# One decoder step with product-key expert retrieval: choices of the sample tile over both partition halves, other rules for adding gathered rows, and moved units

**Profiler page.** The page is one execution under the profiler, slowest core; times in us unless marked ns, Lnnn a source line. Parts: engine busy times, 40 slices in busy tenths (PEclk is TensorE's granted clock), DMA queues, the critical chain, the costliest instruction groups (busy, mean ns, idle before and its releaser), DMA issues.

```text
span 1985.5 us, 20769 instructions
## 1 busy us (share of the span) xinstructions
PE 1451.5 (73%) x7188; PEld 1137.7 (57%) x7188; DVE 1333.5 (67%) x3005; ACT 1033.8 (52%) x2034; POOL 741.9 (37%) x582
## 2 busy tenths in 40 slices
PE   5899968787789888867777656655566665666665
PEld 3799967454455555545555545545455555555554
DVE  3540246999989788787866666676666667766544
ACT  2511026433485332233476666667666667667664
POOL 0000012353333444443444445544444434455562
PEclk8999979798899999988789866677767667677676
DMA  9776358899889999999999999999999999999996
GB/s 394 318 270 208 118 216 359 330 382 382 340 304 365 393 357 379 352 378 361 371 421 416 413 421 409 404 409 407 421 403 421 415 422 403 417 421 420 419 421 248
DMA packets 108089, 730.11 MB, mean 368 GB/s; under 512 B 12624, under 2 KB 17232, under 8 KB 20304
## 3 DMA queue, kind: packets, MB, share of 16 engines
q0 software_dynamic: 82944, 604.02, 74.8%
q1 hardware_dynamic: 23888, 123.69, 16.2%
q10 hardware_dynamic: 1152, 1.07, 0.2%
HBM read 725.68 MB, written 3.06 MB: 367 GB/s over the span
## 4 chain that ended last, share of the span: by engine, by line
DMA 36%; DVE 25%; PE 24%; ACT 9%; issue 3%; POOL 2%; SPq 0%; DVEq 0%; POOLq 0%; ACTq 0%
DMA t_uv_rows<-in_expert_uv,t_arena 27%; PE bank L676 14%; DVE t_uv_rows L1348 9%; DMA t_uv_rows<-in_expert_uv,t_idx 8%; PE v_sum L754 7%; ACT t_uv_rows L929 4%; DVE t_uv_rows L1359 4%; POOL t_uv_rows L584 2%; ACT t_wts L923 1%; DMA t_uv_rows<-in_w_ada 1%; PE bank L629 1%; ACT t_gelus L921 1%; DVE t_choice L1254 1%; DVE t_choice L1255 1%; DVE t_arena L1128 1%
## 5 line engine op out<-in xcount | busy, mean ns | idle before, releaser
L754 PE MATMUL v_sum<-t_ident,t_uv_rows 128*128 128x128 f32 x3760 | 692.5, 351 | 464.4 <-ACT t_uv_rows L929 361.5
L754 PEld LDWEIGHTS v_sum<-t_ident,t_uv_rows 128*128 128x128 f32 x3760 | 583.8, 183 | 582.1 <-ACT t_uv_rows L929 452.0
L1348 DVE CUSTOM_DVE_ANT_0 t_uv_rows<-t_uv_rows,t_arena 128x1024 f32<-128x1024 f32 x384 | 468.6, 1225 | 327.1 <-DMA t_uv_rows<-in_expert_uv,t_arena 321.5
L584 POOL DMA_INDIRECT t_uv_rows<-in_expert_uv,t_arena x384 | 467.3, 1217 | 523.0 <-PE v_sum L754 483.0
L929 ACT ACTIVATE t_uv_rows<-t_uv_rows,t_wts 128x1024 f32<-128x1024 f32 x470 | 540.0, 1149 | 15.3
L676 PE MATMUL bank<-t_arena,t_weights 128*128 128x384 f32 (+1 forms) x1792 | 529.8, 454 | 17.2 <-ACT t_arena L827 8.8
L584 POOL DMA_INDIRECT t_uv_rows<-in_expert_uv,t_idx x192 | 273.9, 1427 | 691.2 <-DVEq L1333 285.7
L921 ACT ACTIVATE t_gelus<-t_dots 128x1 f32<-128x1 f32 x576 | 114.6, 199 | 654.5 <-DVE t_dots L1348 653.9
L676 PEld LDWEIGHTS bank<-t_arena,t_weights 128*128 128x128 f32 x1792 | 334.6, 197 | 182.2 <-issue 36.2
L1348 DVE CUSTOM_DVE_ANT_0 t_uv_rows<-t_uv_rows,t_tok 128x1024 f32<-128x1024 f32 x192 | 229.7, 1220 | 67.1 <-DMA t_uv_rows<-in_expert_uv,t_idx 65.7
L1359 DVE SCALAR_TENSOR_TENSOR t_uv_rows<-t_uv_rows,t_wts 128x1024 f32<-128x1024 f32 x106 | 136.1, 1284 | 20.0 <-ACT t_wts L923 16.2
(11 more groups left out here) (192 smaller groups left out, 915.6 us busy)
## 6 DMA issues: line engine op xcount, KB each, us to landing
t_weights<-in_w_in SPq DMA_DIRECT2D x25, 1024.0 KB, 9.5
t_weights<-in_w_q SPq DMA_DIRECT2D x16, 1024.0 KB, 9.0
t_uv_rows<-in_w_in SPq DMA_DIRECT2D x15, 1024.0 KB, 9.8
t_weights<-in_w_ada SPq DMA_DIRECT2D x12, 1024.0 KB, 6.3
t_uv_rows<-in_w_ada SPq DMA_DIRECT2D x12, 1024.0 KB, 11.4
t_weights<-in_w_branch_b SPq DMA_DIRECT2D x6, 1024.0 KB, 7.6
t_uv_rows<-in_expert_uv,t_arena POOLq DMA_INDIRECT x384, 9.7
t_weights<-in_w_branch_a SPq DMA_DIRECT2D x5, 1024.0 KB, 7.3
```

The source lines that it names most:

```text
L584: pool.indirect_dma_start(out=row(r), out_offset=None, in_=A["expert_uv"], in_offset=bass.IndirectOffsetOnAxis(ap=idx_of(t)[:, n:n + 1], a ...
L754: ins = nc.tensor.matmul(v_sum[:, k * P:(k + 1) * P], v[:, k * P:(k + 1) * P], ident[:, :], is_transpose=True, start=r == of_tile[0] and k ...
L1348: V.tensor_tensor_reduce(out=u, in0=u, in1=h2_rows(t), scale=1.0, scalar=0.0, op0=ALU.mult, op1=ALU.add, accum_out=dots[:, col(r)]).then_i ...
```

**Old kernel.**

| | before |
|---|---|
| median of 3 runs | 1983.25 us (1976.57 to 1984.7) |
| the profiled execution's own time, span | 1987.32 us, 1985.5 us |
| busy: PE, DVE, ACT, POOL | 1451.5, 1333.5, 1033.8, 741.9 us |
| mean granted TensorE clock | 0.811 |
| DMA bytes, mean rate | 730.11 MB, 368 GB/s |
| 400 to 450 us: PE, DVE busy; clock; DMA share | 44.55, 48.50 us; 0.97; 0.99 |
| 1500 to 1550 us: PE, DVE busy; clock; DMA share | 30.49, 32.51 us; 0.73; 1.01 |
| first gather issued; square of the last tile | at 285.63 us; 1.06 us |

**Reference program.**

```python
def one_block(xb):                       # 256 tokens at a time
    q = (xb @ w_q).reshape(PEER_BLOCK, PEER_HEADS, 2, PEER_DHALF)
    s = jnp.einsum('nhpd,hpkd->nhpk', q, keys)          # 8 heads, 2 halves, 128 keys
    top_s, top_i = lax.top_k(s, PEER_TOPK)              # 16 of 128, for each half
    cand = top_s[:, :, 0, :, None] + top_s[:, :, 1, None, :]
    cand_idx = top_i[:, :, 0, :, None] * PEER_NKEYS + top_i[:, :, 1, None, :]
    ...
    best_s, best_j = lax.top_k(cand, PEER_TOPK)         # 16 of 256
    idx = jnp.take_along_axis(cand_idx, best_j, axis=-1)
    gsm = jax.nn.softmax(best_s, axis=-1)
    act = jax.nn.gelu(jnp.einsum('nd,nhkd->nhk', xb, expert_u[idx]))
    wts = gsm * act
    return jnp.einsum('nhk,nhkd->nd', wts, expert_v[idx])

# one layer (DEPTH = 1), in F32, for 512 prompt tokens and for 8 x 8 sample tokens
h = modulate(rmsnorm(x, norm1), sh1, sc1)
mix, ... = mixer_block(h, ...)   # input projection of 5 x 1024 columns, trailing means,
                                 # width-4 convolution, RG-LRU scan, gates, output projection
x = x + g1 * mix
h = modulate(rmsnorm(x, norm2), sh2, sc2)
x = x + g2 * peer_block(h, w_q, sub_keys, expert_u, expert_v)
y = rmsnorm(x, final_norm)       # and the new pool, conv and lru states
```

**Modification.** Tile 0's 64 tokens stand on both halves of the partitions. Before, each choice took two heads on all 128 partitions, and each half kept one of the two; now TensorE writes the scores of one head to the lower half and of the other to the upper half, and each half chooses for one head. Group 0's queries are no longer stored twice. In the start, the last modulation product stands beside the scaling, the token transposes stand after four queries, and one query fewer stands before the first scores. All rows are single up to place 37, pairs stand from 38 to 57, fours from 58 to 81, and from 82 on all are single; before it was single up to 8, fours from 10 to 23 and from 48 to 87, pairs between and to 95 with each third place of 26 to 47 single. Group 1's mixer starts one place earlier and is packed at 5.4 us of TensorE a place instead of 5.6. For the last tile the residual, the squares and their sum go chunk by chunk.

```diff
-LONE_BEFORE, LONE_AMONG, FOURS = 9, range(26, 48, 3), (48, 88)
+PAIRS, FOURS = (38, 58), (58, 82)
 
 
 def mode(p):
 
-    if p < LONE_BEFORE or p >= PAIR0[2] or p in LONE_AMONG:
-        return "lone"
-    if 10 <= p < 24 or FOURS[0] <= p < FOURS[1]:
+    if FOURS[0] <= p < FOURS[1]:
         return ("open", "close")[(p - FOURS[0]) % 2]
-    return "pair"
+    return "pair" if PAIRS[0] <= p < PAIRS[1] else "lone"
 
 
 ...
-RATE, DEBT, SAVED = (5.6, 3.5, 4.6), (1.0, 3.0, 5.0), (5.6, 4.0, 4.6)
+RATE, DEBT, SAVED = (5.4, 3.5, 4.6), (1.0, 3.0, 5.0), (5.6, 4.0, 4.6)
 ...
     for n, unit in enumerate(mixer_units(0)):
-        start.append([unit])
+        start.append([unit] + {"scale1": [("quad", 0, 5)], "shift1": [("modT", 0, 3)]}.get(unit[0], []))
         start += [[u] for u in later.get(n, [])]
-        if unit[0] == "norm":
-            start += [[("quad", 0, 5)]]
-        if unit[0] == "scale1":
-            start += [[("modT", 0, 3)]]
-    start += [[("tok", 0, 0)]]
 
     queries = query_units(0)
     key, *rest = choice_units(0, 0)
-    start += [[u] for u in queries[:5] + [key, queries[5], rest[0], rest[1], queries[6], rest[2], rest[3], queries[7], rest[4]]]
+    start += [[u] for u in queries[:4] + [("tok", 0, 0), key, queries[4], rest[0], rest[1], queries[5], rest[2], rest[3], queries[6], rest[4], queries[7]]]
     s = staggered(start, lambda n, after: [])
 
     pairs = [(t, j) for t in range(TILES) for j in range(PAIRS_OF[t])]
     places = [[] for _ in pairs]
-    lay([("tok", 1, 0)] + queries[8:], places, 0, 0, 1, 1, 2, 3, 4, 5, 5)
-    lay([("square", 1, 0)] + norm_units(1, 0), places, 4, 5, 6, 7, 7, 8)
-    lay(choice_units(0, 1), places, 0, 0, 1, 2, 3, 3)
-    lay(choice_units(0, 2), places, 5, 6, 7, 8, 9, 10)
-    lay(choice_units(0, 3), places, 11, 12, 13, 14, 15, 16)
+    lay([("tok", 1, 0)] + queries[8:], places, 0, 0, 1, 1, 2, 2, 3, 3, 4)
+    lay([("square", 1, 0)] + norm_units(1, 0), places, 3, 4, 5, 6, 6, 7)
+    lay(choice_units(0, 1), places, 0, 0, 1, 2, 2, 3)
+    lay(choice_units(0, 2), places, 5, 6, 7, 8, 8, 9)
+    lay(choice_units(0, 3), places, 10, 11, 12, 13, 13, 14)
     for y in range(4):
-        lay(choice_units(1, y)[:2], places, 17 + 2 * y, 18 + 2 * y)
+        lay(choice_units(1, y)[:2], places, 16 + 2 * y, 17 + 2 * y)
 ...
-    pack(units[:conv], places, 9)
-    pack(units[conv:], places, 24)
+    pack(units[:conv], places, 8)
+    pack(units[conv:], places, 23)
 ...
+        def pieces(t):
+
+            return [slice(k, k + 1) for k in range(KT)] if t == TILES - 1 else [slice(0, KT)]
 ...
-            n = sizes(g)[2] + GROUP_S[g]
+            n = sizes(g)[2]
 ...
-                lo = first_col(t, P) if t else 0
 
                 pe.wait_ge(taken["q"], nth(("q", g, 4 * y + 3)))
                 bank = begin(("score", t, y))
                 for j in range(4):
-                    ins = nc.tensor.matmul(bank[:, j * P:(j + 1) * P], q[:, 4 * y + j, lo:lo + P], keys[:, j, :], start=True, stop=True)
+                    if t:
+                        lo = first_col(t, NS)
+                        ins = nc.tensor.matmul(bank[:, j * P:(j + 1) * P], q[:, 4 * y + j, lo:lo + P], keys[:, j, :], start=True, stop=True)
+                    else:
+
+                        to, side = NS * (j // 2), P * (j % 2)
+                        ins = nc.tensor.matmul(bank[to:to + NS, side:side + P], q[:, 4 * y + j, 0:NS], keys[:, j, :], start=True, stop=True,
+                                               tile_position=(0, to))
                 finish(ins, ("score", t, y))
 ...
-                pe.wait_ge(ysq, t + 1)
                 for k in range(KT):
+                    pe.wait_ge(ysq, t + 1 + (k if t == TILES - 1 else 0))
                     ins = nc.tensor.matmul(bank[:, 0:tokens(t)], ones[:, :], sq[:, k, :], start=k == 0, stop=k == KT - 1)
 ...
-                        q = queries(g)
-                        if s:
-
-                            nc.scalar.activation(q[:, c, 0:NS], bank[:, 0:NS], ACT.Copy)
-                        at = NS if s else 0
-                        nc.scalar.activation(q[:, c, at:], bank[:, 0:n], ACT.Copy).then_inc(taken[kind], 1)
+                        nc.scalar.activation(queries(g)[:, c, :], bank[:, 0:n], ACT.Copy).then_inc(taken[kind], 1)
 ...
-                    act.wait_ge(yfin, t + 1)
-                    nc.scalar.activation(sq_cols(t), y_cols(t), ACT.Square).then_inc(ysq, 1)
+                    for i, piece in enumerate(pieces(t)):
+                        act.wait_ge(yfin, t + 1 + i)
+                        nc.scalar.activation(sq_cols(t)[:, piece, :], y_cols(t)[:, piece, :], ACT.Square).then_inc(ysq, 1)
 ...
-            H2 = 2
+            def heads(t):
+
+                return 2 if t else 1
 ...
-                s = [bank[:, j * P:(j + 1) * P] for j in range(4)]
-                hp = range(4 * y, 4 * y + 4)
+                s = [bank[:, j * P:(j + 1) * P] for j in range(2 * heads(t))]
+                hp = range(2 * heads(t) * y, 2 * heads(t) * (y + 1))
 ...
             def index(t, y):
 
-                w = scratch(t)
-                mine = slice(y * H2 * TOPK, (y + 1) * H2 * TOPK)
-                exps, chosen, sums = w["exps"], w["chosen"], w["sums"]
-                grid = grid_of(w["grid"], 2 * H2)
-                link(V.tensor_tensor(grid, grid, across(w["top_f"]), ALU.mult))
+                w, n = scratch(t), heads(t)
+                mine = slice(y * n * TOPK, (y + 1) * n * TOPK)
+                exps, chosen, sums = w["exps"][:, 0:n, :], w["chosen"][:, 0:2 * n, :], w["sums"][:, 0:n]
+                grid = grid_of(w["grid"][:, 0:512 * n], 2 * n)
+                link(V.tensor_tensor(grid, grid, across(w["top_f"][:, 0:2 * n, :]), ALU.mult))
                 link(V.reduce_sum(chosen, grid, axis=AX.X))
                 first, second = (chosen.rearrange("p (h a) k -> p h a k", a=2)[:, :, a, :] for a in range(2))
                 link(V.scalar_tensor_tensor(out=first, in0=first, scalar=float(NKEYS), in1=second, op0=ALU.mult, op1=ALU.add))
-
-                step = slice(y * TOPK, (y + 1) * TOPK)
-                doubled = ((0, slice(0, NS)), (1, slice(NS, P)))
-                if t:
-                    link(V.tensor_copy(idx_of(t)[:, mine].rearrange("p (h k) -> p h k", h=H2), first))
-                else:
-                    batch(V.tensor_copy(idx0[rows, 0, step], first[rows, odd, :]) for odd, rows in doubled)
+                link(V.tensor_copy(idx_of(t)[:, mine].rearrange("p (h k) -> p h k", h=n), first))
                 dve.sem_inc(idx_done, 1)
                 dve.wait_ge(exp_done, 4 * t + y + 2)
                 link(V.reduce_sum(sums, exps, axis=AX.X))
                 link(V.reciprocal(sums, sums))
-                inv = sums.rearrange("p (h o) -> p h o", o=1).broadcast_to([P, H2, TOPK])
-                if t:
-                    link(V.tensor_tensor(gsm_of(t)[:, mine].rearrange("p (h k) -> p h k", h=H2), exps, inv, ALU.mult))
-                else:
-                    link(V.tensor_tensor(exps, exps, inv, ALU.mult))
-                    batch(V.tensor_copy(gsm0[rows, 0, step], exps[rows, odd, :]) for odd, rows in doubled)
+                inv = sums.rearrange("p (h o) -> p h o", o=1).broadcast_to([P, n, TOPK])
+                link(V.tensor_tensor(gsm_of(t)[:, mine].rearrange("p (h k) -> p h k", h=n), exps, inv, ALU.mult))
 
 ...
-                                                     op0=ALU.mult, op1=ALU.add) for k in range(KT))
-                        dve.sem_inc(v_read, 1)
-                    dve.sem_inc(yfin, 1)
+                        gated = (V.scalar_tensor_tensor(out=y[:, k, :], in0=total[:, k, :], scalar=mod_t[:, 40 + k, SB:NR], in1=x[:, k, :],
+                                                        op0=ALU.mult, op1=ALU.add) for k in range(KT))
+                        if t == TILES - 1:
+                            for ins in gated:
+                                ins.then_inc(yfin, 1)
+                        else:
+                            batch(gated)
+                            dve.sem_inc(v_read, 1)
+                            dve.sem_inc(yfin, 1)
```

More of the change, by code:

```diff
@@ L847, in columns @@
                     elif kind == "yb":
-                        if g and c == 0:
-                            act.wait_ge(taken["score"], nth(("score", 1, 3)))
                         nc.scalar.activation(cols("gy", g)[:, c, :], bank[:, 0:n], ACT.Gelu_apprx_tanh).then_inc(taken[kind], 1)
@@ L913, in softmax_exp @@
                 act.wait_ge(centered, 4 * t + y + 2)
-                part = scratch(t)["exps"]
+                part = scratch(t)["exps"][:, 0:2 if t else 1, :]
                 nc.scalar.activation(part, part, ACT.Exp).then_inc(exp_done, 1)
@@ L1280, in pairs_of @@
                 w = scratch(t)
-                c, l = ([w[x][:, 256 * h:256 * h + 256] for h in range(H2)] for x in ("cand", "less"))
+                c, l = ([w[x][:, 256 * h:256 * h + 256] for h in range(heads(t))] for x in ("cand", "less"))
```

(44 more changed lines are left out.)

**Outcome.** The edit saved 1.5% of the run time.

| | before | after |
|---|---|---|
| median, beside each other | 1983.97 us (4 runs) | 1955.74 us (4 runs, 1948.36 to 1958.65) |
| ratio, 95% interval | | 0.985 (0.9816 to 0.9884) |
| span of the profiled execution | 1985.5 us | 1955.7 us |
| PE, DVE, ACT busy | 1451.5, 1333.5, 1033.8 us | 1470.1, 1247.8, 1090.4 us |
| mean granted clock of TensorE | 0.811 | 0.837 |

A forecast was written before the change was run, and what follows sets the result against it. Bounds: one dependent chain to the first gather, VectorE then TensorE in places 8 to 25, the DMA's pace after place 95. Terms -14 - 5 - 2 + 18 - 2 = -5 us gave 1978 us, range 1955 to 2002.

The forecast's parts named there:

- The start wins 14 us: Chain up to the first gather: modulation product moved 3.63 us, one query later 2.9, first choice halved 7.5; together 14 us.
- Places 0 to 8 win 5 us: Places 0 to 8: the second choice is halved too, not all of it exposed; about 5 us faster.
- The 18 places with single rows: Places 8 to 25: limit passes from VectorE to TensorE, each place 1 us longer, 18 us lost.
- the 8.6 us: TensorE time per place, places 8 to 25: column product 5.7 plus two row sums at 1.8, nearer 8.6 at full clock.
- Places 26 to 95 break even, less 2 us: Places 26 to 95: an addition traded for a sum, rows free sooner, thinner packing leaves room; 2 us less.
- The tail wins 2 us: End of the kernel: squares per chunk overlap most of a 1.06 us square; about 2 us with the sums.
- The slower outcome, 2002 us: Places 8 to 57: 50 added row sums paid in full, 40 us longer rather than 16; slower had chance 0.28.

**Why the prediction was wrong: a row sum was priced near half clock and cost half of that between products.**

The changed kernel took 1955.74 us instead of 1983.97, a ratio of 0.985 (0.9816 to 0.9884), where 5 us were forecast. The main cause of the gain is the halved choices of tile 0: put alone into the kernel before, they gave 0.9907 (0.9876 to 0.9938), 18 of the 28 us. The new rule for single, paired and fourfold rows together with the new packing gives most of the other 10. The main cause of the miss is another: the forecast set 18 us against these gains for row sums on TensorE, and they were not lost.

- *The start wins 14 us: 3.63 for the moved modulation product, 2.9 for one query less before the first scores, 7.5 for the choice.* The first dot product started 8.6 us earlier. The choice took 9.4 instead of 15.7 us, 6.3 less; its operations on 1024 elements went from 1.24 to 0.70 us and not to half. The two moves saved 3.0 to 3.5 us and not 6.5: from the start of the modulation product to the choice it is 23.3 to 23.4 us in the five kernels with the new order and 26.4 to 26.8 in the three with the old one. The load of the query weights is released only when the modulation product ends, and in the new order the first query waits 4.7 to 4.8 us for it; and four queries took 13.3 to 13.5 us where five had taken 14.1 to 14.3. With 1.2 us won ahead of these units, which is no more than executions differ there, the first gather was issued 11.0 us earlier (274.60 against 285.63 us). Of this 2.4 us were lost again: from its issue to the first dot product it is 8.2 to 9.0 us in the five kernels with the new order and 5.8 to 5.9 in the three with the old one. While the second gather was on its way, 1.05 MB of query weights moved beside it, with halved choices alone 0.42 and in the kernel before none. A price was set on the work in front of the gather and none on the traffic that it meets; that this traffic is the cause was not tried alone. What halving buys rests on the lanes: the Trainium skill ("VectorE: DVE Perf Modes", section "Why `tensor_reduce` can't reduce along partition axis") says that each of the 128 lanes is a pipeline of its own and data streams along the free dimension. The trace agrees: with two different heads on the two halves a choice took 9.4 us instead of 15.7.
- *Places 0 to 8 win 5 us.* They won 7.0 us, and with halved choices alone 6.9. With halved choices alone another 3.9 us were won between places 8 and 24, about as much as kernels with the same instructions differ by in one stretch.
- *The 18 places with single rows get 1 us longer each and give 18 us back.* This is the step that failed. They took 128.0 us instead of 132.3, 4.3 us won, which is 22 of the 25 us by which the spans miss the forecast. TensorE did become the limit, busy for 121.45 of the 128.0 us, but at 7.1 us a place and not at 8.6. The term that was mis-sized most is the row sum (eight transposes that add a row into PSUM), read as up to 1.97 us and on average 1.8; the 8.6 us left 1.45 for it. That row stood near the end of the kernel, where the granted clock was 0.50, the lower of the two levels (1.2 GHz). Between column products (16 matmuls each, for 128 output columns of the mixer or the queries) the clock was 1.00 and two row sums took 1.75 us, 0.87 each, and the column product took 5.16 instead of 5.7. With every row of places 8 to 81 single the kernel still took 1963.72 us, and for 215 us TensorE had no gap, with row sums at the same 0.87 us. With the new rule for rows alone the kernel was not slower (0.9964), and places 8 to 24 took 3.3 us more, not some 16. The Trainium skill ("TensorE: Matmul & The Clock Gate", section "What's actually happening") says that the gate passes the full 2.4 GHz when the engine has been busy and 1.2 GHz by default. The trace agrees: in 40 us without a gap the clock was 1.00, and near the end, where TensorE stands idle for 0.5 us before each row sum, the same eight transposes took 1.94 us at 0.56 and 1.09 us at 1.00, 2.5 us apart.
- *The smaller price stood in the trace of the kernel before.* Between 365 and 485 us, where the column product was read as 5.7 us, its nine row sums took 10.6 us, 1.18 each. With 5.7 and twice 1.18 a place would still have come out at 8.1 us, as both were taken at a mean clock of 0.91 and with gaps. Just behind, at 496 us, a product and two row sums stood without a gap in 5.16 and 1.75 us, 6.91 together.
- *Places 26 to 95 break even, less 2 us.* They won 6.7 us. Two things were undone one at a time. With the old rule for rows the changed kernel rose to 0.9927 (0.9899 to 0.9955), some 15 us. With the old packing it rose to 0.9886 (0.9859 to 0.9912), some 7 us, which is not clear of the changed kernel's interval. The traces of all kernels agree on where the new rule wins and loses. In places 48 to 57, where pairs replace fours, the three kernels with fours take 71.4 to 75.9 us and the three with the new rule 63.8 to 67.5. In places 24 to 37, single in the new rule, it is 103.8 to 105.9 us by the old rule and 95.8 to 100.3 by the new one. In places 82 to 95 it loses, 93.5 to 97.9 against 89.9 to 91.7. It also loses in places 38 to 47, where it has pairs throughout: 77.3 against 73.8 and 74.4 us with the new packing, 80.7 and 81.3 against 74.9 and 76.2 with the old one. The packing wins in places 70 to 81, where both packings have the same products and the rows go in fours: 72.8 to 75.3 us with the new one, 79.6 to 83.3 with the old one.
- *Rows and packing are not two sums.* Each alone on top of the halved choices ends near the halved choices alone at place 96 (960.9 and 962.7 against 960.8 us), and together they end at 952.1. One trace each stands behind these numbers, and the ratios of the whole time, 0.9886 and 0.9927 against 0.9907, have overlapping intervals. Why the two need each other stays open.
- *The tail wins 2 us.* From the start of the last place to the end the five kernels with squares and sums chunk by chunk took 17.9 to 20.8 us, the three without 21.8 to 22.5. The changed kernel won 2.5 us there against the kernel before.
- *The slower outcome, 2002 us, from 50 row sums paid in full at 1.8 us in places 8 to 57.* The new rule adds 33 row sums in these places and 50 up to place 95. The kernel before with the new rule alone took 1983.48 us against 1987.93, ratio 0.9964 (0.9946 to 0.9982). The condition, TensorE as the limit, was met; the price was half.

**What to carry to other kernels.**

Read the granted clock of the row from which a TensorE price is taken, and take it from a stretch as dense as the one to be forecast: here the work moved onto TensorE raised the clock of its stretch from 0.88 to 0.94, and a row sum between products cost half of what the sparse row said. Where a small batch was copied onto idle partitions, give each copy its own share of the work: here it paid at the start and in the places right behind it. Before units are reordered, look at what releases the next load: a product that was moved aside still held back the weights of the next one. Compare stretches only where they hold the same work, and judge a rule for sharing rows between engines stretch by stretch: the same rule won 4 to 12 us in places 48 to 57 and lost 2 to 8 in places 82 to 95.

**What the runs showed that had not been expected.**

- The same eight transposes took 1.94 and 1.09 us, 2.5 us apart in one stretch; in a dense stretch sixteen took 1.75 us.
- TensorE held clock 1.00 and no gap at all for 215 us, with DMA at a share of 0.98 beside it. Packing it full with 56 more row sums moved the ratio by 0.0044, about 9 us, with overlapping intervals.
- Packed at 5.4 us of TensorE a place instead of 5.6, places 70 to 81 took 4 to 6 us less with the old rule for rows and 7 to 10 less with the new one, with the same products and rows in them.
- The new order of the first units took 3.0 to 3.5 us off the way to the first choice, but from modulation product to first dot product it is 41.3 to 42.1 us with it and 41.9 without it (halved choices in both), as rows landed later.
